# Retention and RG-LRU trunk on eight cores: weight loads on ScalarE's queue, convolution taps read from PSUM, two rotation buffers

**Trace summary.** One profiled execution on the slowest core, in us unless ns is written; L12 is line 12 of the kernel. 1 busy time (PEld: TensorE's weight loads), 2 busy tenths in 40 slices (PEclk: granted clock), 3 DMA queues, 4 the chain that ended last, 5 costly groups with the idle time before them and its releaser, 6 DMA issues.

```text
span 3017.2 us, 47360 instructions; the slowest of 8 cores (2988.0 to 3017.2 us)
## 1 busy us (share of the span) xinstructions
PE 2504.7 (83%) x11520; PEld 1138.4 (38%) x11520; DVE 2082.2 (69%) x3346; ACT 1779.3 (59%) x2329; POOL 1783.2 (59%) x1922
## 2 busy tenths in 40 slices
PE   0667787979989797998979899898989979798987
PEld 0223233434434343443434344343434434343433
DVE  1384665877768686776868777686877768686763
ACT  0384562857658375755738576573757657374751
POOL 2464555665666666556666656666665666666553
PEclk9778898999999999998989999998999999999998
DMA  8966778577666756766675676667567666757554
GB/s 173 223 149 162 176 186 241 168 188 218 182 196 196 215 164 194 215 178 196 191 213 167 189 220 181 199 189 219 162 188 221 182 198 190 220 165 200 167 165 130
DMA packets 399658, 571.25 MB, mean 189 GB/s; under 512 B 225312, under 2 KB 241696, under 8 KB 381984
## 3 DMA queue, kind: packets, MB, share of 16 engines
q1 hardware_dynamic: 391184, 546.73, 62.9%
q0 software_dynamic: 8208, 21.50, 4.6%
HBM read 434.42 MB, written 104.86 MB: 179 GB/s over the span
## 4 chain that ended last, share of the span: by engine, by line
PE 31%; DVE 17%; DMA 16%; issue 13%; POOL 12%; SPq 7%; ACT 2%; DVEq 1%; POOLq 0%; ACTq 0%
DVE xc L797 5%; PE pb L455 4%; PE pb L463 4%; DMA rt<-wts 4%; PE pb L542 4%; PE pb L535 4%; DMA qkT<-qkr 4%; PE pb L549 4%; PE pb L508 3%; PE pb L529 3%; PE pb L514 3%; DMA wss<-rs 3%; DVE rA L786 2%; SPq L1015 2%; POOL ta L928 2%
## 5 line engine op out<-in xcount | busy, mean ns | idle before, releaser
L797 DVE SCALAR_TENSOR_TENSOR xc<-xl,dq,xc 128x512 f32<-128x512 f32 x384 | 459.6, 1197 | 97.2 <-ACT xc L615 69.1
L455 PE MATMUL pb<-rt,hT 128*128 128x512 bf16 x1024 | 272.8, 430 | 190.7 <-DMA rt<-wts 157.9
L576 ACT ACTIVATE xb<-xb,lrs 128x1024 f32<-128x1024 f32 x64 | 73.3, 1145 | 436.7 <-POOL lrs L865 436.7
L463 PE MATMUL pb<-rt,hT 128*128 128x512 bf16 x1024 | 266.7, 407 | 71.9 <-DVE ob L820 71.9
L815 DVE TENSOR_TENSOR_SCAN ti<-av,carry,ta 128x512 f32<-128x512 f32 x128 | 190.2, 1486 | 190.5 <-POOL ta L928 190.5
L902 POOL TENSOR_TENSOR rB<-rA,ob 128x512 bf16<-128x512 f32 x128 | 163.9, 1281 | 249.3 <-DVE rA L786 249.3
L447 PE MATMUL pb<-rt,hT 128*128 128x512 bf16 x1024 | 238.6, 388 | 76.7 <-DMA hT<-hb 76.1
L529 PE MATMUL pb<-hT,rs 128*128 128x512 bf16 x1024 | 249.5, 388 | 26.6 <-DMA rs<-ws 24.7
L558 PE MATMUL pb<-rt,mrg 128*128 128x512 bf16 x1024 | 237.4, 384 | 39.7 <-DVE rB L734 33.4
L508 PE MATMUL pb<-hT,rs 128*128 128x512 bf16 x1024 | 247.7, 386 | 14.0 <-ACT vb L592 7.1
L542 PE MATMUL pb<-retT,rs 128*128 128x512 bf16 x1024 | 245.7, 383 | 14.2 <-DMA rs<-wss 7.3
(11 more groups left out here) (97 smaller groups left out, 5607.4 us busy)
## 6 DMA issues: line engine op xcount, KB each, us to landing
rs<-wss SPq DMA_DIRECT2D x720, 256.0 KB, 3.4
rt<-wts SPq DMA_DIRECT2D x120, 1024.0 KB, 8.1
xb<-x SPq DMA_DIRECT2D x64, 512.0 KB, 5.7
hscr<-xb SPq DMA_DIRECT2D x64, 512.0 KB, 3.9
ob<-hscr SPq DMA_DIRECT2D x64, 512.0 KB, 5.2
out<-ob SPq DMA_DIRECT2D x64, 512.0 KB, 9.2
rscr<-rB SPq DMA_DIRECT2D x128, 128.0 KB, 2.7
rs<-ws POOLq DMA_DIRECT2D x48, 256.0 KB, 5.5
```

Source lines behind the costliest of these rows:

```text
L455: i = e.matmul(to, hT[m % 3][:, kc, s * 128:(s + 1) * 128], w[:, kc * 512:(kc + 1) * 512], start=(kc == 0), stop=(kc == 7))
L463: i = e.matmul(to, hT[m % 3][:, kc, s * 128:(s + 1) * 128], w[:, kc * 512:(kc + 1) * 512], start=(kc == 0), stop=(kc == 7))
L797: e.scalar_tensor_tensor(xc[p][:], xl[p][:, tap + 1:tap + 513], Q(w, c), xc[p][:], ALU.mult, ALU.add).then_inc(d_cv, 1)
```

**Timings so far.**

- time, median of 3 runs: 3200.73 us (3016.93 to 3211.89)
- profiled execution: 3018.74 us, span 3017.2 us
- spans of the 8 cores: 2988.0 to 3017.2 us
- granted TensorE clock, mean by core: 0.932 to 0.941

**Computes.**

```python
def reference(x, ...):            # x (8, 8192, 1024) float32, one layer
    h = layer_norm(x, ln_in_g, ln_in_b)
    q, k, v, g_ret, x_lru, g_lru, m_ret, m_lru = split(h @ w_in)   # 512, 512, then 6 x 1024 columns
    ret = chunk_retention(rotary(q), rotary(k), v)                 # 4 heads, chunks of 64, carried state
    ret_branch = (silu(g_ret) * head_group_norm(ret)) @ w_ret_proj
    xc = causal_depthwise_conv(x_lru, conv_w, conv_b)              # 4 taps
    r, i = sigmoid(block_diag(xc, w_a) + b_a), sigmoid(block_diag(xc, w_x) + b_x)
    a = exp(-8 * r * softplus(-lam))
    hl = linear_scan(a, sqrt(1 - a * a) * (i * xc))
    lru_branch = (silu(g_lru) * hl) @ w_lru_proj
    merged = sigmoid(m_ret + b0) * ret_branch + sigmoid(m_lru + b1) * lru_branch
    return layer_norm(alpha * h + merged @ w_out, ln_out_g, ln_out_b)
```

**Modification.** All weight loads are issued from ScalarE's queue. The slab ring has 6 slots, and a load stands a little later in the plan; the first casts are Q's weights. ScalarE no longer copies x_lru to SBUF: VectorE's three taps read the PSUM bank, shifted, and leave out the first columns, for which GpSimd prepares a 3-column correction (`fix`) once per step from the last 3 columns of the step before. The PSUM bank of x_lru is held until the last tap. Rotation has two `rB` buffers. The 1 MB transpose (`rett`) stands at 30 us of the step instead of 9. VectorE's waits for constants move to their first users.

```diff
-N_S = 5
+N_S = 6
...
         p.put(t0 - 20.0, "r_ld", i)
+        p.put(t0 + 12.0, "fix", i)
     if 0 <= i - 1 < nm:
-        p.put(t0 + 9.0, "rett", i - 1)
+        p.put(t0 + (30.0 if i < nm else 5.0), "rett", i - 1)
...
-        p.put(p.now - 3.0, "x_hi", i, j)
         te = p.pe(ITEM_US, "xl", i, j)
-        p.put(te + 0.1, "x_cp", i, j)
-        p.put(te + 0.8, "x_ho", i, j)
-        p.put(te + 1.4, "taps", i, j)
-        p.put(te + 4.5, "x_cb", i, j)
+        p.put(te + 0.1, "x_id", i, j)
+        p.put(te + 1.1, "taps", i, j)
+        p.put(te + 4.0, "x_cb", i, j)
...
-            at = last[units[j - SLOTS[r]]][0] + ITEM_US + 0.05 if j >= SLOTS[r] else -100.0 + j + 5 * (r == "s")
+            if j >= SLOTS[r]:
+                at = last[units[j - SLOTS[r]]][0] + ITEM_US + 1.0
+            elif j:
+                at = -50.0 + j + 4 * (r == "s")
+            else:
+                at = -100.0 if r == "t" else -46.0
...
-        rB = T("rB", [128, 512], F32)
+        rB = [T("rB%d" % i, [128, 512], F32) for i in range(2)]
...
-        hist = T("hist", [128, 8, 3], F32)
+        hist = T("hist", [128, 3, 8], F32)
+        fix = T("fix", [128, 8, 3], F32)
+        part = T("part", [128, 6, 8], F32)
...
+        def load(q, e, r, j):
+
+            slot_left(q, r, j)
+            u = rings[r][j][1]
+            kept(q, r, first_of[r, u])
+            e.dma_start(out=slot_of(r, j)[:], in_=(wts_d if r == "t" else wss_d)[u]).then_inc(w_in[r][j % SLOTS[r]], 16)
...
-                    to = bank(t, d_id, d + 1)
+                    to = bank(t, d_cv, 4 * d + 4)
...
+                if k == "load":
+                    load(q, e, t[1], t[2])
...
-                elif k == "x_cp":
+                elif k == "x_id":
                     c = t[2]
                     d = m * 8 + c
                     p = d % 2
                     q.wait_ge(d_xl, d + 1)
-                    q.wait_ge(d_cv, 3 * (d - 1))
-                    q.wait_ge(d_ho, d - 1)
-                    e.copy(xl[p][:, 4:516], src("xl", m, c)).then_inc(d_cp, 1)
+                    q.wait_ge(d_fx, 3 * (m + 1))
                     q.wait_ge(d_p, d - 1)
                     q.wait_ge(d_cb, d - 1)
+                    e.copy(hist[:, :, c], src("xl", m, c)[:, 509:512])
                     e.activation(xc[p][:], src("xl", m, c), AF.Identity, bias=Q(Q_CB, c), scale=Q(Q_W3, c)).then_inc(d_id, 1)
...
-            q.wait_ge(k_ln[0], 16)
-            q.wait_ge(k_ln[2], 16)
-            q.wait_ge(k_mask, 16)
-            q.wait_ge(k_set, 5)
...
-                    b4 = rB[:].rearrange("p (h two d) -> p h two d", h=4, two=2)
+                    b4 = rB[p][:].rearrange("p (h two d) -> p h two d", h=4, two=2)
                     cosb = rot[:, s * 192:s * 192 + 64].unsqueeze(1).unsqueeze(1).to_broadcast([128, 4, 2, 64])
                     sinb = rot[:, s * 192 + 64:s * 192 + 192].rearrange("p (two d) -> p two d", two=2).unsqueeze(1).to_broadcast([128, 4, 2, 64])
                     e.tensor_tensor(a4, p4, cosb, ALU.mult)
-                    q.wait_ge(b_q, m * 4 + (s if u == 0 else 4))
-                    q.wait_ge(b_k, m * 4 + (0 if u == 0 else s))
                     e.tensor_tensor(b4, p4[:, :, ::-1, :], sinb, ALU.mult).then_inc(b_t, 1)
...
+                    x = src("xl", m, c)
                     q.wait_ge(d_id, d + 1)
-                    q.wait_ge(d_hi, d + 1)
-                    for n, (tap, w) in enumerate(((2, Q_W2), (1, Q_W1), (0, Q_W0))):
-                        q.wait_ge(d_cv, 3 * d + n)
-                        e.scalar_tensor_tensor(xc[p][:], xl[p][:, tap + 1:tap + 513], Q(w, c), xc[p][:], ALU.mult, ALU.add).then_inc(d_cv, 1)
+                    e.tensor_tensor(xc[p][:, 0:3], xc[p][:, 0:3], fix[:, c, :], ALU.add).then_inc(d_cv, 1)
+                    for n, w in ((1, Q_W2), (2, Q_W1), (3, Q_W0)):
+                        q.wait_ge(d_cv, 4 * d + n)
+                        e.scalar_tensor_tensor(xc[p][:, n:512], x[:, 0:512 - n], Q(w, c), xc[p][:, n:512], ALU.mult, ALU.add).then_inc(d_cv, 1)
...
-                        e.tensor_tensor(rA[p][:], rA[p][:], rB[:], ALU.add).then_inc(b_k, 1)
+                        e.tensor_tensor(rA[p][:], rA[p][:], rB[p][:], ALU.add).then_inc(b_k, 1)
...
-                elif k == "x_hi":
-                    c = t[2]
-                    d = m * 8 + c
-                    if d == 0:
+                elif k == "fix":
+                    if m == 0:
                         e.dma_start(out=rgw[:].rearrange("p a b c -> p (a b c)"), in_=rgw_d).then_inc(k_rgw, 16)
-                    q.wait_ge(d_cv, 3 * (d - 1))
-                    q.wait_ge(d_ho, d - 7)
-                    e.tensor_copy(xl[d % 2][:, 1:4], hist[:, c, :]).then_inc(d_hi, 1)
-                elif k == "x_ho":
-                    c = t[2]
-                    d = m * 8 + c
-                    q.wait_ge(d_cp, d + 1)
-                    q.wait_ge(d_hi, d + 1)
-                    e.tensor_copy(hist[:, c, :], xl[d % 2][:, 513:516]).then_inc(d_ho, 1)
+                    q.wait_ge(k_dq, 18)
+                    q.wait_ge(d_id, 8 * m)
+                    q.wait_ge(d_cv, 32 * m)
+                    for n, (h, w) in enumerate(((2, Q_W1), (1, Q_W0), (2, Q_W2), (1, Q_W1), (0, Q_W0))):
+                        e.tensor_tensor(part[:, n, :], hist[:, h, :], dq[:, w, :], ALU.mult)
+                    e.tensor_tensor(fix[:, :, 2], hist[:, 2, :], dq[:, Q_W0, :], ALU.mult).then_inc(d_fx, 1)
+                    q.wait_ge(d_fx, 3 * m + 1)
+                    e.tensor_tensor(part[:, 5, :], part[:, 2, :], part[:, 3, :], ALU.add)
+                    e.tensor_tensor(fix[:, :, 1], part[:, 0, :], part[:, 1, :], ALU.add).then_inc(d_fx, 1)
+                    q.wait_ge(d_fx, 3 * m + 2)
+                    e.tensor_tensor(fix[:, :, 0], part[:, 5, :], part[:, 4, :], ALU.add).then_inc(d_fx, 1)
...
-                if k == "load":
-                    r, j = t[1], t[2]
-                    u = rings[r][j][1]
-                    slot_left(q, r, j)
-                    kept(q, r, first_of[r, u])
-                    e.dma_start(out=slot_of(r, j)[:], in_=(wts_d if r == "t" else wss_d)[u]).then_inc(w_in[r][j % SLOTS[r]], 16)
-                elif k == "keep":
+                if k == "keep":
```

More of the change, by code:

```diff
@@ L326, in build_program @@
         mrg = T("mrg", [128, 8, TM], BF16)
-        xl = [T("xl%d" % i, [128, 516], F32) for i in range(2)]
         xc = [T("xc%d" % i, [128, 512], F32) for i in range(2)]
@@ L341, in build_program @@
         u_ = rA
-        retg = [rB[:].bitcast(BF16)[:, 0:512], rB[:].bitcast(BF16)[:, 512:1024]]
+        retg = [rB[0][:].bitcast(BF16)[:, 0:512], rB[0][:].bitcast(BF16)[:, 512:1024]]
         def Sem(name):
@@ L364, in build_program @@
         g_mm, g_s = [Sem("g_" + n) for n in ("mm", "s")]
-        d_hi, d_xl, d_cp, d_id, d_ho, d_cv, d_cb, d_a, d_i, d_ta, d_ti, d_ex, d_th, d_sq, d_p, d_q, d_b, d_sn, d_ca, d_gl, d_sg, d_lr = [
-            Sem("d_" + n) for n in ("hi", "xl", "cp", "id", "ho", "cv", "cb", "a", "i", "ta", "ti", "ex", "th", "sq", "p", "q", "b", "sn",
+        d_fx, d_xl, d_id, d_cv, d_cb, d_a, d_i, d_ta, d_ti, d_ex, d_th, d_sq, d_p, d_q, d_b, d_sn, d_ca, d_gl, d_sg, d_lr = [
+            Sem("d_" + n) for n in ("fx", "xl", "id", "cv", "cb", "a", "i", "ta", "ti", "ex", "th", "sq", "p", "q", "b", "sn",
                                     "ca", "gl", "sg", "lr")]
@@ L571, in act_program @@
                 k, m = t[0], t[1]
-                if k == "a_n":
+                if k == "load":
+                    load(q, e, t[1], t[2])
+                elif k == "a_n":
                     a, p = m * 4 + t[2], t[2] % 2
@@ L708, in dve_program @@
                     q.wait_ge(a_mv, a + 1)
+                    q.wait_ge(k_ln[0], 16)
                     e.scalar_tensor_tensor(xb[p][:], xb[p][:], lmv[p][:, 0:1], lnig[:], ALU.subtract, ALU.mult).then_inc(a_h1, 1)
@@ L739, in dve_program @@
                     q.wait_ge(c_o, c - 1)
+                    q.wait_ge(k_mask, 16)
                     e.tensor_tensor(sTm[c % 2][:].rearrange("p a b -> p (a b)"), src("sc", m, t[2])[:, 0:256],
@@ L748, in dve_program @@
                     q.wait_ge(c_sb, before)
+                    q.wait_ge(k_set, 5)
                     for hl in range(2):
@@ L840, in dve_program @@
                         q.wait_ge(f_mv, f + 1)
+                        q.wait_ge(k_ln[2], 16)
                         e.scalar_tensor_tensor(o[:], o[:], omv[s % 2][:, 0:1], lnog[:], ALU.subtract, ALU.mult).then_inc(f_n1, 1)
@@ L876, in pool_program @@
                         q.wait_ge(b_T[0][p], 16 * (m * 2 + s // 2))
-                        e.tensor_tensor(qkr[0][p][:], rA[p][:], rB[:], ALU.add).then_inc(b_q, 1)
+                        e.tensor_tensor(qkr[0][p][:], rA[p][:], rB[p][:], ALU.add).then_inc(b_q, 1)
                     else:
-                        e.tensor_tensor(rA[p][:], rA[p][:], rB[:], ALU.add).then_inc(b_k, 1)
```

(3 more changed lines are left out.)

**Effect.** Run time went up by 13.7%.

The changed kernel takes 3454.90 us, median of 4 runs (3425.70 to 3479.42). Against the kernel before, whose 4 runs beside it lay at 3013.43 to 3211.89 us, the ratio is 1.137, 95% interval 1.128 to 1.146. (This ratio, and every ratio and time of a kernel from here on, leaves out the runs in which one die ran slower than the other.) The profiled execution took 3439.65 us, on the slowest core a span of 3438.1 us.

A forecast was written before the change was run, and what follows sets the result against it. The prediction took settled stretches as bound by TensorE running back to back, with losses in each step's first part. Its sum: 3017 - 165 - 45 - 25 - 20 + 65 = 2827 us, predicted as 2830 us, range 2720 to 2960 us.

The forecast's parts named there:

- the minus 165 us for V's weights: First part of each step: V's second unit, loaded from ScalarE's queue, is hardly waited for; minus 165 us, slow clock included.
- The late transpose: The 1 MB transpose at 30 us of each step instead of 9; the prediction's sum had no term for it.
- Taps from PSUM cost 0.68 us each and take 45 us off TensorE's waits: VectorE's taps: 0.68 us each from PSUM, not 5.26 us for three; minus 45 of TensorE's 71.9 us of waits.
- The second rotation buffer gives 25 us: First part of each step: a second rotation buffer unties VectorE from GpSimd; minus 25 us.
- The start gains 20 us: Kernel start: the layer norm no longer waits 38.0 us for the mask, Q's weights come first; minus 20 us.
- ScalarE fills up and costs 65 us: ScalarE becomes nearly as full as TensorE through load issues, and its waits also hold weights back; plus 65 us.
- The strongest way to the slower side: ScalarE paces every block: ScalarE, 87 of 93 us busy, lengthens each of 128 blocks by 2 us: about 3080 us; chance 0.08 for slower.

**Why the prediction was wrong.**

The main cause of the 13.7% is one meeting of transfers to which the prediction gave no term in its sum. The 1 MB transpose of the retention output, on SyncE's queue, was moved from 9 to 30 us of the step, and there ScalarE's queue issues two 1 MB weight loads while it runs. The transpose then takes 47 us to land (median) instead of 6.7, and the loads 30 to 44 us in the four steps read, where the median of all such loads is 7.5. SyncE's queue is held for 33 us (median), the load of x behind it comes late, ScalarE stands in its program at the layer norm that needs it, V's casts stand behind that, and TensorE waits 436.3 us in 13 steps. With one wait added, so that ScalarE issues no load until the transpose has landed, the kernel took 3002.84 us, where the changed kernel took 3439.65. With the loads back on SyncE's queue alone it took 1.003 of before, with the transpose back at its old place alone 3034.49 us, and with a plain copy in the transpose's stead 3075.70 us. The second queue, the late place and the transpose are each needed for the loss. Of these, the added wait, the old place and the copy were each run once; the differences of 360 us and more are far above the spread of the kernel before (3013.43 to 3028.79 us).

Of the 613 us between the forecast sum of 2827 us and the profiled 3439.65 us, 437 are this meeting. The other 176 us are gains that didn't come, first among them the minus 165 us for V's weights.

Point by point:

- *The late transpose.* It was a line of the diff, and the sum took it at nothing. It is the meeting above, worth 437 us: this is the step that made the kernel slower.
- *The wait for V's second weight unit (157.9 us) goes once the load is on ScalarE's queue; with the slow clock behind it, minus 165 us.* This step failed as well, by itself: in the kernel before with nothing changed but the queue of its loads, the wait was 148.7 us. The prediction took "the load only has to follow the end of the old unit's last use" from SyncE's side and did not walk ScalarE's program to the load's place. In the changed kernel it was 180.3 us, and with the transpose put back at its old place 206.2 us: three waits for GpSimd stood ahead of the load, which in the step read there went out some 13 us after the slot was free. Only when the load was placed earlier in ScalarE's program did the wait fall, to 29.5 us, and even then only 68 us of time were gained, as V's casts were next.
- *Taps from PSUM cost 0.68 us each and take 45 us off TensorE's waits.* The price was nearly right: 0.75 us each, VectorE's taps 459.6 to 287.3 us in all. The wait for the merge op fell by 54.5 us (by 10.3 us when only the queue of the loads was changed), though no run has the taps alone, so that this is due to them is argued and not shown. But the bank of x_lru is now held until the last tap, and TensorE waits 90.0 us for that. By the waits the term was plus 35 us and not minus 45.
- *The second rotation buffer gives 25 us.* The waits for `rB` before V and the output projection, 66.2 us, went to almost nothing; but with the loads back on SyncE's queue the time was no shorter than before (1.003), as new waits for the taps (85.1 us) and for V's casts (69.2 us) stood in their place.
- *The start gains 20 us.* It did not: the first matmul waited 59.4 us for its transposed input where it had waited 62.7. The wait for the mask is gone, and VectorE waits up to 50.1 us for x in its place.
- *ScalarE fills up and costs 65 us.* ScalarE did not fill up over the run: 1723.8 us busy and, not counted in that, 840 issues at 0.33 us, 277 us, together 2001 of 3438 us. What cost time was its order. "A wait in its program now also holds the weights back" stood in the prediction, but as part of a small term.
- *The strongest way to the slower side: ScalarE paces every block.* It was not that. In the blocks TensorE was still busy 48.35 of 53 us (86.41 of 93 before); the loss sits at the V part, once per step.

The change minus this meeting is worth about nothing: 3002.84 us beside 3014.99 with the added wait, 1.003 with the loads on the old queue.

What the runs leave open is how the DMA engines come to spend 180 ns on a small packet of the transpose that takes 23 ns otherwise, and whether it is the transposing or its thousands of 256-byte packets that the loads collide with. Also open are the 50 us between the plain copy (3075.70 us) and the kernel with the loads back on SyncE's queue (3025 us).

The Trainium skill, "DMA: Bandwidth & Descriptors", section "Issuing engines are not separate DMA queues", has DMAs of all issuing engines interleave on the same 16 engines, and a second issuer save only issue time. By that rule the move is neutral for the DMAs themselves; the trace agrees for the slab loads (3.3 us to landing, before 3.4) and not for a transpose with loads issued into it (46.9 us, before 6.7). The same page, "Rules for kernel authors", warns that transposes from two queues corrupt each other's data, and says of a transpose next to ordinary DMAs that it "needs nothing". That row is about the data; for the time the measurement decides, and the wait that took 437 us out of the kernel is one that this transpose did need.

**What to carry to other kernels.**

Before a transfer is moved to another engine's queue, walk that engine's program to the place of the issue: it goes out after the last wait ahead of it, not when its slot is free. Where a large DMA transpose and large plain loads go out on two queues, keep loads from being issued while it runs, by order or by a wait, and measure; loads already in flight only delayed it here (11.9 us to landing, 6.7 before). And look at how much is moved for the time booked: here the two queues booked the DMA engines to 136% while 78 GB/s moved, and that was the sign of the collision.

**What the runs showed of the hardware.**

- A 1 MB transpose landed in 6.7 to 8.9 us (medians) at an early place, on one queue or two; in 11.9 to 13.1 us at the late place without 1 MB loads issued into it from the other queue; in 46.9 us (median) with two 1 MB loads of another queue issued into it. Those loads took 30.4 to 43.9 us in four steps, and in the step with 43.9 us all transfers together moved 78 GB/s, where a transpose with the loads ahead of it already drained, in the kernel with the added wait, ran at 287 to 294 GB/s.
- Loads issued 2 us before the transpose did no such harm: 2.06 MB beside it, 266 GB/s.
- VectorE's taps with both inputs in SBUF took 743 to 4082 ns, with GpSimd busy 59% of the span; with one input in PSUM and GpSimd busy 49% all 384 took 746 to 751 ns. The Trainium skill, "SBUF — State Buffer", section "Who interferes with whom", names a port pair that VectorE and GpSimd share under an exclusive lock; the trace agrees, in that the spread is gone with one SBUF input.
- A transpose instruction holds the queue that issues it: 4.4 us (median) before, 33 us in the collision. A load issue took 0.33 us (median) on ScalarE's queue; on SyncE's it took 0.32 us for a slab and 0.38 us for a 1 MB unit.
